# Replacing the table-based silu of the gates by an exponential and VectorE arithmetic

**Trace summary.** The page is one execution under the profiler, slowest core; times in us unless marked ns, Lnnn a source line. Parts: engine busy times, 40 slices in busy tenths (PEclk is TensorE's granted clock), DMA queues, the critical chain, the costliest instruction groups (busy, mean ns, idle before and its releaser), DMA issues.

```text
span 3541.2 us, 74089 instructions; the slowest of 8 cores (3524.3 to 3541.2 us)
## 1 busy us (share of the span) xinstructions
PE 3010.1 (85%) x28696; PEld 1763.3 (50%) x28696; DVE 1087.0 (31%) x2473; ACT 2464.3 (70%) x2557; POOL 128.8 (4%) x169
## 2 busy tenths in 40 slices
PE   6985888888888988888889887988798888888885
PEld 6542444544444545444445454555455555554553
DVE  1431234324334253243342432321132023103103
ACT  1223566676676766766667675979887997898994
POOL 1212200000000000000000000000000000000000
PEclk9897999999999999999999999999999999999998
DMA  8888535243143432432523322212221222123121
GB/s 265 234 183 167 132 72 140 77 105 111 48 120 89 78 117 64 104 111 52 133 68 82 102 58 79 96 43 76 80 82 49 81 87 61 58 67 98 59 67 53
DMA packets 242134, 340.75 MB, mean 96 GB/s; under 512 B 136064, under 2 KB 144640, under 8 KB 237056
## 3 DMA queue, kind: packets, MB, share of 16 engines
q1 hardware_dynamic: 229120, 276.10, 28.1%
q0 software_dynamic: 12672, 59.91, 7.2%
HBM read 259.19 MB, written 80.42 MB: 96 GB/s over the span
## 4 chain that ended last, share of the span: by engine, by line
PE 43%; ACT 22%; issue 15%; DVE 9%; DMA 2%; ACTq 1%; DVEq 0%; SPq 0%
ACT sb_PT L1421 21%; PE ps_psB L1343 13%; PE ps_psA L1263 8%; PE ps_psC L1375 7%; PE ps_psC L1380 7%; PE ps_psC L1390 3%; PE ps_psA L1296 2%; DVE sb_SGA L1573 2%; PE ps_psA L1308 1%; DMA sb_xg<-xsb 1%; DVE sb_FB L1555 1%; DVE sb_OBo L1535 1%; PE ps_psA L1280 1%; PE ps_psC L1331 1%; DVE sb_FB L1540 1%
## 5 line engine op out<-in xcount | busy, mean ns | idle before, releaser
L1421 ACT ACTIVATE sb_PT<-ps_psA,sb_cfar 128x1024 bf16<-128x1024 f32 x1280 | 1345.1, 1114 | 561.7 <-PE ps_psA L1263 393.6
L1343 PE MATMUL ps_psB<-sb_VA,sb_PT 128*128 128x129 bf16 x16384 | 1241.0, 222 | 7.9 <-DVE sb_OBr L1621 4.6
L1343 PEld LDWEIGHTS ps_psB<-sb_VA,sb_PT 128*128 128x128 bf16 x16384 | 1022.1, 99 | 379.5 <-issue 241.0
L1263 PE MATMUL ps_psA<-sb_QT,sb_KT 64*128 64x512 bf16 x4096 | 737.6, 387 | 279.6 <-ACT sb_PT L1421 262.5
L1421 ACT ACTIVATE sb_PT<-ps_psA,sb_farS 128x1024 bf16<-128x1024 f32 x768 | 801.2, 1113 | 70.0 <-PE ps_psA L1263 64.3
L1263 PEld LDWEIGHTS ps_psA<-sb_QT,sb_KT 64*128 64x128 bf16 x4096 | 191.7, 93 | 717.1 <-issue 670.9
L1375 PE MATMUL ps_psC<-sb_xg,sb_W 128*128 128x512 bf16 x1352 | 387.8, 388 | 25.9 <-DVE sb_xg L1464 17.4
L1380 PE MATMUL ps_psC<-sb_W,sb_xg 128*128 128x512 bf16 x1280 | 358.6, 387 | 40.7 <-DVE sb_VS L1482 12.8
L1390 PE MATMUL ps_psC<-sb_WO,sb_OT 128*128 128x512 bf16 x768 | 224.6, 385 | 43.9 <-DVE sb_OBo L1535 28.2
L1426 ACT ACTIVATE sb_PT<-ps_psA 128x768 bf16<-128x768 f32 (+1 forms) x192 | 153.4, 803 | 103.8 <-PE ps_psA L1308 95.5
L1619 DVE COPY sb_OBr<-ps_psB 128x780 f32<-128x780 f32 x48 | 46.3, 964 | 492.9 <-PE ps_psB L1343 492.9
(11 more groups left out here) (109 smaller groups left out, 1873.1 us busy)
## 6 DMA issues: line engine op xcount, KB each, us to landing
sb_VA<-vd SPq DMA_DIRECT2D x256, 260.0 KB, 3.1
sb_KT<-kd SPq DMA_DIRECT2D x256, 256.0 KB, 2.7
sb_XF<-xp POOLq DMA_DIRECT2D x32, 512.0 KB, 12.8
xsb<-xs POOLq DMA_DIRECT2D x16, 1024.0 KB, 20.3
sb_FB<-xp SPq DMA_DIRECT2D x32, 512.0 KB, 4.6
yp<-sb_FB SPq DMA_DIRECT2D x32, 512.0 KB, 3.0
ut<-sb_xg SPq DMA_DIRECT2D x12, 1024.0 KB, 7.7
sb_xg<-ut SPq DMA_DIRECT2D x12, 1024.0 KB, 4.9
```

The lines of the kernel that those rows point to most:

```text
L1263: ins = e.matmul(out=psA[:, (slot * 2 + m) * 512:(slot * 2 + m + 1) * 512], lhsT=KT[m * 64:(m + 1) * 64, kc:kc + 128], rhs=QT[T % 2][m * 6 ...
L1343: ins = e.matmul(out=psB[:, o:o + 129], lhsT=PT[s % 4][:, c * 128:(c + 1) * 128], rhs=VA[:, vc:vc + 129], start=(i == 0 and c % 3 == 0), s ...
L1421: e.activation(out=PT[s % 4][:], in_=psA[:, slot * 1024:(slot + 1) * 1024], func=AF.Exp, bias=col, scale=1.0).then_inc(s_ex, T_.hit('ex', ...
```

**Starting point.**

| what | value |
|---|---|
| median of the runs | 3547.25 us |
| the profiled execution's own time | 3542.84 us |
| its span on the slowest core | 3541.2 us |
| TensorE matmul busy | 3010.1 us (85%) |
| ScalarE busy | 2464.3 us (70%) |
| VectorE busy | 1087.0 us (31%) |
| silu activations of the gates (L1433 and L1435), 24 | 22.9 and 22.8 us |
| table loads around them (L1431 and L1436), 24 | 15.4 and 15.4 us |
| VectorE's three passes for an output half (L1535, L1540, L1544) | 690, 693 and 694 ns each |
| ScalarE's share of the chain that ended last | 22%, TensorE's 43% |

**Task.**

```python
def hybrid_layer(x, c, ...):
    mod = silu(c) @ w_ada + b_ada
    shift, scale, gate = split(mod, 3)
    u = x * (1.0 + scale) + shift
    qa, ka, va, ga, qb, kb, vb, gb = split(u @ w_in, SPLIT_OFFSETS)
    oa = window_gqa(qa, ka, va, sink, rel_bias) * silu(ga)
    ob = diff_attention(qb, kb, vb, ..., rel_bias, lambda_init) * silu(gb)
    h = concatenate([oa, ob]) @ w_out
    return layer_norm(ALPHA * x + gate * h, ln_g, ln_b)
```

**Patch.** The silu x * sigmoid(x) is computed as x / (1 + exp(-x)), and the step `si` is gone, with its two table loads. The two gate tiles are cut into eight pieces of 128x512. For each piece ScalarE writes exp(-x) in f32 into one of two halves of `OBr` (step `se`), and VectorE adds 1, takes the reciprocal and multiplies with x, in place (step `sd`). The plan emits one `se` for each pair, and the `sd` of the piece before it; from the copy of a finished head into `OBr` until three pairs later it emits none. `se` waits for the piece two before it to be through VectorE, since it reuses its half.

```diff
@@ -163,7 +163,8 @@
     bg = []
     cur = []
     later = []
-    state = dict(pair=0, prev=None)
+    gates, pending, gated = [], [], []
+    state = dict(pair=0, prev=None, open=False)
 
     def add(k, **a):
         a['k'] = k
@@ -293,10 +294,10 @@
             stream(0)('K')
             prep_window_keys(0)
             prep_window_queries(0)
-            do('si', T=0)
+            bg.append(('do', lambda: set_gates(0)))
             tile_x(1)
         else:
-            do('si', T=T)
+            bg.append(('do', lambda: set_gates(T)))
         if T < 8:
             part = stream(2 * T)
             if T > 0:
@@ -387,15 +388,42 @@
                     n = total
         return n
 
+    def set_gates(T):
+        gates.extend((T, x) for x in range(8))
+        gated.append(T)
+
+    def gate_step():
+
+
+        if state['open']:
+            return
+        gate_end()
+        if gates:
+            T, x = gates.pop(0)
+            add('se', T=T, x=x)
+            pending.append((T, x))
+
+    def gate_end():
+        if pending:
+            T, x = pending.pop()
+            add('sd', T=T, x=x)
+
+    def gates_done(T):
+        while any(t == T for t, x in gates + pending):
+            gate_step()
+
     def due():
         for x in [x for x in later if x[0] <= state['pair']]:
             later.remove(x)
             x[1]()
+        gate_step()
 
     def head_done(v):
         if v['h'] == 0:
-            while left_of('O') or not any(x['k'] == 'si' and x['T'] == v['T'] for x in plan):
+            while left_of('O') or cur or v['T'] not in gated:
                 take(8)
+            run_do()
+            gates_done(v['T'])
         add('db', **v)
 
     def products(p, n):
@@ -403,6 +431,7 @@
         if p['kind'] == 'w':
             for it in p['items']:
                 add('pv', kind='w', **it)
+            gates_done(p['T'])
             add('wn', T=p['T'], qb=p['qb'], c0=p['c0'])
             if p['c0'] == 2:
                 add('wt', T=p['T'], qb=p['qb'])
@@ -429,9 +458,12 @@
             load_piece()
         if b['i'] == b['NB'] - 1:
             v = dict(T=b['T'], h=b['h'], d=b['d'])
+            gate_end()
+            state['open'] = True
             add('dc', **v)
             for part in range(3):
                 later.append((state['pair'] + 1 + part, lambda part=part: add('dn', part=part, **v)))
+            later.append((state['pair'] + 3, lambda: state.update(open=False)))
             later.append((state['pair'] + 5, lambda: add('rs', **v)))
             later.append((state['pair'] + 6, lambda: head_done(v)))
         state['pair'] += 1
@@ -445,7 +477,7 @@
             add('nb', kind='w', **it)
             add('ex', kind='w', **it)
             add('pv', kind='d', **before)
-            if before is a or cur:
+            if n and (before is a or cur):
                 take(-(-n // 2))
         finish()
         pair_done(a, b)
@@ -1081,7 +1113,8 @@
         s_rl = sem("rl")
         s_rs = sem("rs")
         s_on = sem("on")
-        s_sg = sem("sg")
+        s_ge = sem("ge")
+        s_gd = sem("gd")
         s_mv = sem("mv")
         s_lr = sem("lr")
         s_fo = sem("fo")
@@ -1406,6 +1439,13 @@
                     work(n, a)
 
 
+        def gate_piece(T, x):
+
+            return SGB[T % 2][:, x * 512:(x + 1) * 512] if x < 4 else SGA[:, (x - 4) * 512:(x - 3) * 512]
+
+        def gate_exp(i):
+            return OBr[:, (i % 2) * 520:(i % 2) * 520 + 512]
+
         def act_main(e):
             q = Queue(e)
             for n, a in enumerate(plan):
@@ -1426,14 +1466,15 @@
                         e.activation(out=dap(PT[s % 4], lo, [[1024, 128], [384, 2], [1, w]]),
                                      in_=dap(psA, slot * 1024 + lo, [[2048, 128], [512, 2], [1, w]]),
                                      func=AF.Exp).then_inc(s_ex, T_.hit('ex', n, s))
-                elif k == 'si':
-                    T = a['T']
-                    e.preload_act_table_set("silu_and_others")
-                    q.wait_ge(s_ev, T_.at('ev', ('G', T)))
-                    e.activation(out=SGB[T % 2][:], in_=SGB[T % 2][:], func=AF.Silu)
-                    q.wait_ge(s_ev, T_.at('ev', ('GA', T)))
-                    e.activation(out=SGA[:], in_=SGA[:], func=AF.Silu).then_inc(s_sg, T_.hit('sg', n, T))
-                    e.preload_act_table_set("natural_log_exp_and_others")
+                elif k == 'se':
+                    T, x = a['T'], a['x']
+                    i = 8 * T + x
+                    q.wait_ge(s_ev, T_.at('ev', ('G', T) if x < 4 else ('GA', T)))
+                    q.wait_ge(s_sq, T_.before('sq', n))
+                    if i >= 2:
+                        q.wait_ge(s_gd, i - 1)
+                    e.activation(out=gate_exp(i), in_=gate_piece(T, x), func=AF.Exp, scale=-1.0).then_inc(
+                        s_ge, T_.hit('ge', n))
                 elif k == 'rs':
                     q.wait_ge(s_sq, T_.at('sq', a['d']))
                     e.activation(out=lnq[:], in_=ssq[:], func=AF.Ln, bias=eps_sub[:], scale=1.0 / 128.0).then_inc(
@@ -1566,7 +1607,7 @@
                                      in1=expsink[:, 2 * c0:2 * c0 + 4], op=ALU.add), n, (n, 'd'))
                 q.wait_ge(s_dv, T_.at('dv', (n, 'd')))
                 mine(e.reciprocal(out=rew[:], in_=den[:]), n, (n, 'r'))
-                q.wait_ge(s_sg, T_.at('sg', T))
+                q.wait_ge(s_gd, 8 * T + 8)
                 q.wait_ge(s_dv, T_.at('dv', (n, 'r')))
                 for x in range(4):
                     o = qb * 512 + (2 * c0 + x) * 64
@@ -1621,10 +1662,21 @@
                     e.tensor_copy(out=OBr[:, 780:1040], in_=psB[:, 1024:1284]).then_inc(s_dc, T_.hit('dc', n, a['d']))
                 elif k == 'dn':
                     normalize(n, a)
+                elif k == 'sd':
+                    T, x = a['T'], a['x']
+                    i = 8 * T + x
+                    q.wait_ge(s_ge, i + 1)
+                    g = gate_exp(i)
+                    mine(e.tensor_scalar(out=g, in0=g, scalar1=1.0, scalar2=None, op0=ALU.add), n, ('g1', i))
+                    q.wait_ge(s_dv, T_.at('dv', ('g1', i)))
+                    mine(e.reciprocal(out=g, in_=g), n, ('g2', i))
+                    q.wait_ge(s_dv, T_.at('dv', ('g2', i)))
+                    e.tensor_tensor(out=gate_piece(T, x), in0=g, in1=gate_piece(T, x), op=ALU.mult).then_inc(
+                        s_gd, T_.hit('gd', n))
                 elif k == 'db':
                     d, T, h = a['d'], a['T'], a['h']
                     q.wait_ge(s_rs, T_.at('rs', d))
-                    q.wait_ge(s_sg, T_.at('sg', T))
+                    q.wait_ge(s_gd, 8 * T + 4)
                     for qb in range(4):
                         o = h * 512 + qb * 128
                         ins = e.scalar_tensor_tensor(out=SGB[T % 2][:, o:o + 128],
```

**Predicted.** Each tile's start was taken to bound the kernel, with ScalarE and TensorE in lockstep and VectorE's pieces slower than the pairs. Stalls and matmul waits less 6.3 us saved lose 12 or 13 us a tile, +150 us: 3700 us, range 3615 to 3790.

**Effect.** The edit cost 5.2% of the run time.

The changed kernel takes 3731.95 us (median of 4 runs, 3721.24 to 3737.54). That is 1.052 times the time before, with a 95% interval of 1.0479 to 1.0561: 186 us more. (Runs of the kernel before in which one half of the chip was clocked lower are left out of the ratio; the undisturbed ones took 3545.27 and 3547.25 us.) The profiled execution took 3737.54 us, with a span of 3736.0 us on its slowest core.

The account below looks back on a forecast made before the run.

Parts of the forecast that it names:

- The reciprocal was sized by a line through two tiny ones: VectorE's reciprocal in each gate piece: 178 ns for 4 elements plus 6 ns per further element, 3.2 us for 512.
- A piece takes VectorE 4.6 us: At each tile's start, add, reciprocal and product of one gate piece together hold VectorE about 4.6 us.
- ScalarE waits in order for the piece two back: At each tile's start, from the third piece on, ScalarE stalls: 14 us in a late tile, 15 us in an early one.
- Matmuls wait for VectorE to empty their bank: At each tile's start, background matmuls wait for the last two pieces before VectorE evicts their bank: about 4 us.
- What is given back: The old gate code's hold on ScalarE, nearly all on the path: 6.3 us a tile, 76 us in all, at most.
- A tile loses 12 or 13 us: Net loss per query tile, stalls less 6.3 us saved: about 12 us, or 13 with the granted clock falling in waits.
- twelve tiles give +150 us: Over the whole kernel, the loss of 12 or 13 us per tile, taken for all twelve query tiles: +150 us.
- The strongest way to the other side: If the reciprocal streams like the product, a piece takes 2 us, about 3.5 us a tile is saved: 3505 us; within 2%, 11%.

**Why the prediction was right, and where a term was short.**

The forecast was 3700 us, in a range of 3615 to 3790 us, and slower with a chance of 87%. Measured were 3732 us.

**The main cause is VectorE's reciprocal.** One 128x512 f32 reciprocal takes 3.35 us, which makes each of the 96 pieces (a 128x512 cut of a tile's gates, to which VectorE adds 1, takes the reciprocal and multiplies) 4.6 us long on VectorE, in a stretch where a pair of key blocks lasts 2.4 to 3.3 us. With a multiplication of the same shape in its place (427 ns) and all else as changed, the kernel took 3505 to 3512 us in place of 3732.

- *The reciprocal was sized by a line through two tiny ones* (178 ns for 4 elements, 202 ns for 8): 3.2 us were forecast, 3.35 measured. Two small rows of one operation gave its slope, which a product of the same shape (0.70 us) would have hidden. The Trainium skill bears on this: the page "VectorE: DVE Perf Modes", section "First, the fixed hardware budget", says that a reciprocal is an iterated division with a repeat count of 8. Read as eight cycles for each element at that page's 0.96 GHz, this would be an estimate of 8.3 ns; the traces show 6.25 ns, and they decide.
- *A piece takes VectorE 4.6 us*: 4.60 us from one piece to the next. That this agrees to the digit is partly luck. The sum needs about 0.7 us for the add, which took 0.42; the longer reciprocal and the gaps between the three instructions made up for it.
- *ScalarE waits in order for the piece two back* (it may not overwrite that piece's half of the buffer): 14 us of stall in a late tile (8 to 11, of the sample) and 15 us in an early one (1 to 7, of the prompt) were forecast. The waits for a product are (24.3 + 24.1) / 4 = 12.1 us and (54.8 + 36.9) / 6 = 15.3 us. The stretch from the first to the eighth exponential, forecast at 31 and 38 us, took 31.8 and 34.4 us, which is 12 us more in both than with the reciprocal replaced by the multiplication. So the mechanism held, and its size was 2 to 3 us too high. With one piece in every second pair of key blocks these waits are gone outside tile 0, and a late tile is as long as before the change.
- *Matmuls wait for VectorE to empty their bank*, about 4 us per tile: the right mechanism, sized too low. Behind the eighth exponential another 7 us are lost in an early tile and 5 us in a late one. TensorE's longest wait of that kind went from 3.0 to 6.0 us, and in the six tiles 2 to 7 all of them together went from 14.7 to 61.0 us.
- *The two terms were added up as if each stood alone.* In an early tile they do not: spacing the pieces took away 15.3 us of ScalarE's waits, but the tile was still 11.0 us longer than before the change. ScalarE waited for logits instead (487 us in tiles 2 to 7, after 369), and TensorE for its bank as before (66 us, after 61). VectorE had 22.65 us of work in the first 50 us of such a tile before the change, and the pieces add 37 us. A wait of up to 4.9 us at the copy of the first head, which the spacing itself brought, is part of the 11 us. Sixteen half pieces, one in each pair, left 13.0 us, but ScalarE's waits came back with them, so the share of the length of one piece stays open. Placing the pieces behind the output projection, or spacing them wider, was not tried.
- *What is given back*, 6.3 us per tile and 76 us in all: without any silu the kernel took 3458 to 3477 us, 79 us less. Right within the interval; by the trace a tile became 7 to 8 us shorter, and the first 4.8 us.
- *A tile loses 12 or 13 us*: 12.1 us were measured in a late tile and 14.4 in an early one.
- *The step that was mis-sized is "twelve tiles give +150 us"*, which took all tiles as alike. In tile 0 the window attention follows the gates at once, so nothing runs beside the pieces: eight of them stand in a row, 8 x 4.6 = 37 us, where the old silu took 6.3 us. That tile lost 30.5 us, not 12.5. With its gates done by the table again, the tile's loss was 0.3 us and the kernel took 3703 and 3711 us. On the two longest cores a transfer that landed late added 13 us in the same tile, which the prediction did not have. It isn't the reciprocal's: with the multiplication in its place, and with the silu left out altogether, two cores lose 10 to 14 us by the same wait. Why it lands late there was not tested. Of the 36 us missing in +150, tile 0 makes 18, the transfer about 13 and the other eleven tiles 12; start and end of the kernel took about 6 us less.
- *The strongest way to the other side* named 3505 us, should the reciprocal stream like a product. The kernel with the multiplication in its place took 3505 to 3512 us. It got there a little otherwise, with 4.7 to 4.8 us saved in eleven tiles instead of 3.5 in twelve and 7.8 us lost in the first. That kernel computes no silu; it shows what the rest of the change is worth, and no cheaper form of 1 / (1 + exp(-x)) was tried.

**What to carry to other kernels.**

- An engine that is busy for 31% of the whole span, as VectorE was here, can be full where new work is put: it came to 95% there. Read its load in windows of that stretch, and set the added time per step against the length of a step there.
- Cost an operation by its own slope from two of its rows, not by a neighbour of the same shape. And before multiplying a loss per tile by the number of tiles, look at the first tile, where work that elsewhere runs in the background may have nothing beside it.
- Work on an engine that paces the pipeline is on the path even if its busy share is 70%: taking 74 us of it away (76.5 us of silu activations and table loads, less 2.5 us for what stood in for them) gave 79 us.

**What the runs showed of the hardware.**

- The f32 reciprocal of VectorE grows by (3353 - 1753) / 256 = 6.25 ns for each element in a partition, between the means for 512 and 256 columns. A multiplication by a constant over the same 512 f32 elements takes 427 ns, and a product with a second tensor 692 ns.
- TensorE's granted clock is 0.86 in the first 63.1 us of tile 3 after the change, against 0.93 in the 50.0 us before it, and 0.99 to 1.00 in the rest. The matmuls of the output projection, which lie there, went from a mean of 385 to 436 ns, and their busy time from 224.6 to 259.7 us, 35 us more without a matmul more. Two rows of TensorE in tile 3 of the changed kernel:

```profile
1140.47 1.02 PE L1423 MATMUL ps_psC<-sb_WO,sb_OT 128*128 128x512 bf16 x4 [2.36 <-DVE sb_OBo L1576]
...
1149.91 1.86 PE L1423 MATMUL ps_psC<-sb_WO,sb_OT 128*128 128x512 bf16 x4 [6.00 <-DVE sb_OBo L1576]
```

  Behind a wait of 6.00 us the same four matmuls take 1.86 us in place of 1.02: the lower level of 1.2 GHz in place of 2.4 GHz.

- A table load took 1.28 us and the silu behind it began 1.29 us after the load's start, so the two loads of a tile cost 2.6 us. The rows behind the two loads in the kernel before, which started at 3185.12 and 3190.14 us:

```profile
3186.41 1.91 ACT L1433 ACTIVATE sb_SGB<-sb_SGB 128x2048 bf16<-128x2048 bf16 x1
...
3191.44 4.15 ACT L1421 ACTIVATE sb_PT<-ps_psA,sb_cfar 128x1024 bf16<-128x1024 f32 x4
```

  The Trainium skill, page "ScalarE: Activation LUTs", section "What ACT_TABLE_LOAD costs", gives about 1283 ns for the load, which agrees, and a drain of about 1380 ns with it, for which the timeline of the kernel before has no room at this place; here the measurement decides.
